# Twelve extra matmuls with an unread result after the scale broadcast of five norms

**Profile.** The page is one execution under the profiler, slowest core; times in us unless marked ns, Lnnn a source line. Parts: engine busy times, 40 slices in busy tenths (PEclk is TensorE's granted clock), DMA queues, the critical chain, the costliest instruction groups (busy, mean ns, idle before and its releaser), DMA issues.

```text
span 2299.9 us, 30879 instructions
## 1 busy us (share of the span) xinstructions
PE 2080.4 (90%) x10100; PEld 1670.2 (73%) x10100; DVE 1124.7 (49%) x1853; ACT 728.5 (32%) x1163; POOL 1076.2 (47%) x615
## 2 busy tenths in 40 slices
PE   6878988978999999755799999999999999999997
PEld 5647767766787888544677888887877777888886
DVE  5788663255668686677534122133127733232232
ACT  4213153342331322434342222233224533222222
POOL 4455613624665754751254444455455425444443
PEclk9989987999999999977899999999998989999998
DMA  4314001322233333200132333333320002333332
GB/s 131 83 32 118 29 1 37 92 36 65 83 100 91 92 101 88 58 1 0 46 91 82 92 101 91 101 91 96 99 74 1 0 28 82 101 98 94 99 93 73
DMA packets 334348, 165.21 MB, mean 72 GB/s; under 512 B 21958, under 2 KB 333638, under 8 KB 334278
## 3 DMA queue, kind: packets, MB, share of 16 engines
q1 hardware_dynamic: 333520, 163.65, 25.0%
q10 hardware_dynamic: 758, 0.69, 0.1%
HBM read 161.96 MB, written 2.10 MB: 71 GB/s over the span
## 4 chain that ended last, share of the span: by engine, by line
PE 57%; issue 14%; POOL 8%; DVE 8%; POOLq 5%; ACT 3%; DVEq 3%; DMA 1%; SPq 0%; ACTq 0%
PE ACC L1235 15%; PE ACC L1236 15%; PE ACC L1239 15%; POOL WL L940 7%; POOLq L950 2%; PE ST L1574 1%; PE O L1330 1%; PE ACC L1364 1%; PE O L1332 1%; PE O L1331 1%; POOLq L1089 1%; DVEq L1756 1%; PE FOUR L1330 1%; POOLq L1077 1%; DVE CV L1752 1%
## 5 line engine op out<-in xcount | busy, mean ns | idle before, releaser
L940 POOL TENSOR_TENSOR WL<-RAW,WH 128x1024 fp32r<-128x1024 f32 x300 | 728.1, 2429 | 864.2 <-ACT WH L482 770.5
L1235 PE MATMUL ACC<-PH,WH 128*128 128x512 f32 x1248 | 498.8, 400 | 35.1 <-DVE DS L1762 12.9
L1236 PE MATMUL ACC<-PL,WH 128*128 128x512 f32 x1248 | 494.8, 396 | 0.0
L482 ACT ACTIVATE WH<-RAW 128x1024 fp32r<-128x1024 f32 x300 | 316.0, 1054 | 511.3 <-PE ACC L1239 455.6
L1235 PE MATMUL ACC<-QH,WH 128*128 128x512 f32 (+1 forms) x1136 | 433.8, 386 | 25.5 <-ACT WH L482 21.8
L1236 PE MATMUL ACC<-QL,WH 128*128 128x512 f32 (+1 forms) x1136 | 429.4, 382 | 0.0
L1235 PEld LDWEIGHTS ACC<-PH,WH 128*128 128x128 f32 x1248 | 240.3, 193 | 95.8 <-DVE DS L1762 14.2
L1239 PE MATMUL ACC<-PH,WL 128*128 128x512 f32 x1248 | 308.6, 389 | 0.0
L1236 PEld LDWEIGHTS ACC<-PL,WH 128*128 128x128 f32 x1248 | 240.1, 192 | 49.8
L1239 PE MATMUL ACC<-QH,WL 128*128 128x512 f32 (+1 forms) x1136 | 269.2, 379 | 7.2 <-POOL WL L940 7.2
L1235 PEld LDWEIGHTS ACC<-QH,WH 128*128 128x128 f32 x1136 | 217.7, 192 | 77.2 <-issue 24.0
(11 more groups left out here) (410 smaller groups left out, 2602.5 us busy)
## 6 DMA issues: line engine op xcount, KB each, us to landing
RAW<-in_mlp_w_dram SPq DMA_DIRECT2D x128, 512.0 KB, 4.0
RAW<-in_w_gate_dram SPq DMA_DIRECT2D x22, 512.0 KB, 3.8
RAW<-in_w_up_dram SPq DMA_DIRECT2D x22, 512.0 KB, 3.8
RAW<-in_w_in_dram SPq DMA_DIRECT2D x16, 512.0 KB, 3.8
RAW<-in_w_down_dram SPq DMA_DIRECT2D x16, 512.0 KB, 3.9
RAW<-in_ssm_w_glu_dram SPq DMA_DIRECT2D x16, 512.0 KB, 3.9
RAW<-in_w_kvf_dram SPq DMA_DIRECT2D x16, 512.0 KB, 4.0
RAW<-in_w_k_cross_dram SPq DMA_DIRECT2D x8, 512.0 KB, 4.1
```

The source lines that it names most:

```text
L482: act.activation(WH[:, s], RAW[:, s], ACT.Copy).then_inc(w_hi, 1)
L940: pool.tensor_tensor(WL[:, s], RAW[:, s], WH[:, s], ALU.subtract).then_inc(w_lo, 1)
L1235: pe.matmul(ACC[s][:, 0:n], WH[:, s, k, :], xh[:, k, :], start=(k == 0), stop=False)
L1236: pe.matmul(ACC[s][:, 0:n], WH[:, s, k, :], xl[:, k, :], start=False, stop=False)
```

**Timings so far.**

| what | before |
|---|---|
| median of three runs | 2297.39 us |
| the profiled execution | 2302.03 us |
| its span | 2299.9 us |
| mean granted TensorE clock | 0.941 |
| TensorE busy | 2080.4 us (90%) |
| VectorE busy | 1124.7 us (49%) |
| GpSimd busy | 1076.2 us (47%) |
| ScalarE busy | 728.5 us (32%) |
| TensorE's share of the chain that ended last | 57% |

**Task.**

```python
def rmsnorm(x, g):
    xf = x.astype(jnp.float32)
    y = xf * lax.rsqrt(jnp.mean(xf * xf, axis=-1, keepdims=True) + EPS)
    return (y * g.astype(jnp.float32)).astype(x.dtype)
...
    hq = rmsnorm(x, norm_cross_g)                    # norm "cross"
    qc = (hq @ w_q_cross)
...
    hf = rmsnorm(x, norm_ffn_g)                      # norm "ffn"
    g = causal_dwconv(hf @ w_gate, ffn_conv_w, ffn_conv_b)
    x = x + (jax.nn.silu(g) * (hf @ w_up)) @ w_down
...
        h = h + sqrelu_mlp(rmsnorm_2(h, mlp_norm[i]), mlp_w1[i], mlp_w2[i])   # "mlp0", "mlp1"
        if i == N_A_LAYERS - 1:
            k, v, cum_log_f = shared_kv(h, kv_norm, w_kvf, b_f)               # "kv"
```

**Patch.** In `normed`, which is called for the norms cross, ffn, mlp0, kv and mlp1, twelve matmuls of the rounded identity IDR against chunks of the activations' high part follow the broadcast. They write the bank O, which holds nothing then; nobody reads what they leave, and the next real user of O starts with a matmul that overwrites it.

```diff
@@ -1465,6 +1465,8 @@
                 column_sums(norm)
                 unit(START[name] + 1, 1, xh, xl)
                 spread_scales(norm)
+                for k in range(12):
+                    pe.matmul(O[:], IDR[:], xh[:, k % KC, :], start=True, stop=True)
                 with pe.Fori(1, pairs) as i:
                     for s in range(2):
                         unit(unit_at(name, i, s), s, xh, xl)
```

**Forecast.** It took the kernel as bound by TensorE where the change acts. 2297.4 plus a cost of 2.2 less a return of 5.1 gave 2294.5 us, 8 times in 10 between 2289 and 2300.5.

**Effect.** The kernel needs nearly the same time, 0.37% less.

| | before | after |
|---|---|---|
| median, 8 executions each on one chip | 2296.38 us | 2288.69 us |
| ratio | | 0.9963 (95%: 0.9951 to 0.9975) |
| the profiled execution | 2302.03 us | 2287.59 us |
| its mean granted clock | 0.941 | 0.947 |

The change makes the kernel 8.5 us faster (0.0037 x 2296.4; 5.7 to 11.3). The two profiled executions differ by 14.4 us, and some 6 us of that is not the change: the executions of one kernel lie up to 13 us apart here. One execution of the kernel before took 8436.75 us and is left out of every comparison.

The account below looks back on a forecast made before the run.

Parts of the forecast that it names:

- the mechanism at the stops: At the five norms: twelve matmuls fill TensorE's stop after the broadcast, so the granted clock should not fall behind four stops.
- the starting point: Whole kernel before the change: taken as 2297.4 us, to which cost was added and from which return was subtracted.
- the return of 5.1 us: Behind the stops of cross, kv, mlp0 and mlp1: low-clock stretches avoided, 1.7 us each at two, 0.85 each at two.
- mlp0 and mlp1: Stops of 4.21 us: the twelve fit at no cost, some 1.6 us stays idle, so half counted, 0.85 us saved each.
- The price at ffn: At ffn, stop of 1.75 us with no low clock after it: the twelve are pure cost, 0.8 us.
- cross and kv: At cross, stop of 1.86 us, kv taken alike: next unit about 0.7 us later, filled stop saves 1.7 us each.
- The rival that was named: Further short stops of ffn and mlp stages: two new low stretches of 1.7 us, 2303 us; any slower result had 0.08.

**Why the prediction was wrong.**

It foretold 2294.5 us, 2.9 us faster, with a range of 2289.0 to 2300.5; the kernel took 2288.69 us, 8.5 us faster by the ratio. The direction and the mechanism at the stops were right, the size was not. 1.0 us of the miss is only the starting point, 2297.4 against the 2296.4 of the comparison.

**The main cause of the gain, right in kind:** after a stop TensorE's granted clock falls to the lower of its two levels (1.2 against 2.4 GHz), and the unit behind the stop runs its matmuls 0.43 us apart instead of 0.227. Twelve matmuls in the stop, between the broadcast of the scales and the next unit, prevent that. At mlp0 and mlp1, the time from the broadcast to the low part of the next unit (its last eight matmuls) fell from 10.60 us to 8.97 and 8.99. From the broadcast of mlp0 to that of kv, all four traces with the twelve at mlp0 have 356.4 us and all six others 358.0. With the twelve at these two alone the kernel took 2295.46 us, ratio 0.9979 (0.9966 to 0.9992), 4.8 us faster, and put ahead of the broadcast, where they leave the stop empty, they made it 6.9 us slower. The Trainium skill, "TensorE: Matmul & The Clock Gate", Part 1, gives 426.7 ns from start to start of a 512-column bf16 matmul at the lower level, which these traces agree with, and 215.7 ns at the full one, where they show 227.

**The step that failed, the return of 5.1 us:** it counted only the low stretches right behind four stops, and put at nothing, without a reason, any gain from fewer low stretches elsewhere. In the second timing of the change, beside the kernel before, the time at the lower level fell from 268 to 242 us, averaged over the executions, and the stretches behind the stops hold only some 11 of these 26 us. In time, some 3 to 5 us of the gain lie outside the stops. Where they come from is open. The errors at the single stops nearly cancel: right in each, the sum would have been 3.5 us faster and not 2.9.

**A term of it that was too small, mlp0 and mlp1:** the twelve leave 1.4 us of the 4.2 us stop idle, and the forecast gave this even odds of a fall, 0.85 us each instead of 1.7. In all four traces with twelve there (the change twice, the two sites alone, all but kv) the clock stayed up at both, and each gave 1.6 us: 1.5 us missing from the forecast in sum. With six matmuls, 2.82 us stay idle and the clock falls, with the full 10.60 us back.

**The price at ffn:** forecast 0.8 us. The low part of the unit behind comes 0.77 us late, but one unit later TensorE had a wait of its own, and 0.39 us remain. Filled alone, ffn gave a ratio of 1.0001 (0.9987 to 1.0015).

**A term that was too large, cross and kv:** forecast 0.7 us lost and 1.7 regained, 1.0 net each; against the one trace of before it is 0.92 and 0.89. The 0.7 is near the 0.68 measured, but its subtraction does not give it: 2.7 us of matmuls less a stop of 1.86 is 0.84, and less the 1.75 at ffn 0.95, where the forecast has 0.8. And the trace of before had both low stretches, which not every execution has: with the same unfilled stop of 1.86 us no low stretch followed in two of five traces at cross, and in two of six at kv. On average each is worth 0.3 to 0.4 us, and with kv filled alone the kernel was no faster (ratio 1.0011, 1.0001 to 1.0021). The forecast had seen the warning, a stop of 1.75 us at ffn without a fall, and took it for a property of ffn. The Trainium skill, "TensorE: Matmul & The Clock Gate", Part 1, says of the slow matmuls at the start of one kernel that their number varied from run to run. The traces here agree in kind for the slow matmuls behind a stop, by the counts above.

**What the sum left out:** the stops (sites), put right, give 3.2 us at mlp0 and mlp1, 0.7 at cross and kv, less 0.4 at ffn: 3.5 us, or 4.7 against the one trace of before. Two timings of the change gave 8.5 (5.7 to 11.3) and 7.4 us (4.4 to 10.6). The remaining 3 to 5 us, 1 to 2 by the low ends of the intervals, are open. The traces point at the attention stages behind cross and kv. From the broadcast of cross to that of ffn, five traces with a fill at cross (one of them with six matmuls) have 161.4 to 163.7 us, 162.6 on average, and five without 162.0 to 166.7, 164.4 on average. From the broadcast of kv to that of mlp1, four with a fill at kv (again one with six) have 339.3 to 344.5, 342.3 on average, and six without 341.3 to 348.1, 344.2 on average. That is 1.8 and 1.9 us, where the stops themselves explain 0.3 to 0.4 each; but the groups overlap, so this is not shown. Nor do the timings show it: mlp0 with mlp1, cross, ffn and kv, each alone, gave 4.8, 1.6, -0.2 and -2.5 us, 3.7 in sum, and all but kv 1.8 (-1.4 to 5.0). Whether all five together have an effect of their own, or the timings of the single parts were unlucky, is not settled. The second timing of the change was made on another chip than kv alone and all but kv, and a run with the sites in pairs, or more executions of each, was not made.

**The rival that was named,** new low stretches in short stops further on and 2303 us, did not come about.

**What to carry to other kernels.**

A stop of TensorE costs more than its length: add the slow stretch that may follow it, here 1.6 us for a unit that sets the pace. If the stop ends on another engine, independent matmuls with an unread result stood in it here for nothing as long as they ended before the stop did: twelve in a stop of 4.2 us, six in one of 1.9. Where twelve outlasted the stop of 1.9 us, the next unit was 0.7 us late, and ahead of the instruction that others wait for they cost their full time. By these rows twelve at mlp0 and mlp1 with six at cross and kv and none at ffn would be the better choice, an estimate of 5.2 us (3.2 and 2.0) from the stops alone; it was not run. Before a single trace's slow stretch is put into a sum, ask whether it is there in every execution: the empty stops of 4.2 us were followed by one in five traces of five, those of 1.9 us in seven cases of eleven, the one of 1.75 us in none of five.

**What the runs showed of the hardware that was not expected.**

One kernel's time spreads by more than the change moves it, and most of the spread goes with the granted clock: executions of the kernel before lay between 2290.98 and 2304.08 us, and its mean clocks between 0.939 and 0.947, with the longer times mostly at the lower clocks. The timeline of the profiled execution can differ from the next by 6 us by the middle of the kernel with no edit in between. For a change of 0.3% one pair of traces is enough to time a site where the low stretch is always there (mlp0, mlp1), and not enough at one where it comes and goes (cross, kv), nor for the kernel.
